# One SBUF block and one store for the end states of an mLSTM and pooling decoder layer

### What does this kernel compute?

```python
hn = rmsnorm(x, g_mix)
proj = jnp.einsum('btd,dc->btc', hn, w_in)            # q, k, v, o, gates, u
...
h_cell, C1, n1, m1 = mlstm_chunkwise(q, k, v, i, f, C0, n0, m0, chunk)   # C: (B, 4, 128, 128)
h_m = head_rmsnorm(h_cell, g_head) * o
u_ext = jnp.concatenate([buf0, u], axis=1)            # 15 carried rows, then the new ones
p = multiscale_pool(u_ext, pos0)                      # windows 2, 4, 8, 16, minus the token
p = jnp.einsum('btgc,gcd->btgd', p, w_pool).reshape(Bx, T, POOL_WIDTH) * pool_scale
x = x + jnp.einsum('btc,cd->btd', concatenate([h_m, p]), w_out)
h2 = rmsnorm(x, g_ffn)
x = x + jnp.einsum('btf,fd->btd', silu(h2 @ w_gate) * (h2 @ w_up), w_down)   # 2816 wide
return x, C1, n1, m1, u_ext[:, -POOL_BUF:]            # then the final rmsnorm of x
```

### Which lines change?

The end states (`C_st`, the copy of the pooling rows `u_end`, `buf_s`, `n_s`, `C_s`) get adjacent columns of one SBUF tensor of 128 rows by 1152 words, and one DRAM output `state_out` of the same shape takes them in one store. `m_end` and `m_s` keep their own stores. GpSimd copies the two pooling buffers into the block (128 x 60 words each); VectorE writes `n_s` and `C_s` there directly. The store waits for all its parts. The host cuts the output into the same ten arrays.

```diff
--- before.py
+++ after.py
@@ -49,6 +49,7 @@
 
 VEC_COLS = (("g_ffn", KT), ("g_final", Q), ("g_head", H), ("pool_scale", G), ("b_tok", 2 * H),
             ("b_row", 1), ("m0", 1), ("n0", H), ("buf", G * BUF))
+STATE_COLS = (("C_end", H * (P + 1)), ("u_end", G * BUF), ("buf_s", G * BUF), ("n_s", H), ("C_s", H * P))
 CONST_COLS = (("ident", P), ("before", P), ("cap", P), ("inv_count", G * N), ("pad", HT * 2 * H), ("run", H * HT), ("quad", NQ), ("fold", Q))
 
 
@@ -61,6 +62,7 @@
 
 
 VEC, NVEC = spans(VEC_COLS)
+STATE, NSTATE = spans(STATE_COLS)
 CONST, NCONST = spans(CONST_COLS)
 
 
@@ -87,7 +89,7 @@
 
 STEPS = {
     "pool_set": "ones_set*2 half_set rows_zeroed first_lo*4 ubuf_first own_xn_lo",
-    "pool_second": "v_tok_one s_decayed win1 win2 win3 win4 h_rstd s_rstd",
+    "pool_second": "v_tok_one s_decayed win1 win2 win3 win4 ends_copied*2 h_rstd s_rstd",
     "act_norm": "tables first_hi*4 own_sq wg_hi*2 own_std own_xn_hi hist_std",
     "act_gates": "gates_rows row_abs row_exp row_ln f_abs f_exp f_ln hist_w g_row em_row s_exp",
     "act_heads": "k_by_tok w_exp h_squared",
@@ -137,13 +139,9 @@
     C_d = inp("state_C", [P, H, P])
     y_d = outp("y", [P, D])
     y_s_d = outp("y_s", [Q, Q])
-    C_end_d = outp("C_end", [P, H, P + 1])
+    state_out_d = outp("state_out", [P, NSTATE])
     m_end_d = outp("m_end", [H, 1])
-    u_end_d = outp("u_end", [P, G, BUF])
-    C_s_d = outp("C_s", [P, H, P])
-    n_s_d = outp("n_s", [P, H])
     m_s_d = outp("m_s", [H, 1])
-    buf_s_d = outp("buf_s", [P, G, BUF])
     rows_d = nc.dram_tensor("rows_between", [H, 2, P], F32).ap()
 
     base = nc.sbuf_base + (-nc.sbuf_base) % 32
@@ -240,12 +238,16 @@
     y_tok = nc.alloc_sbuf_tensor_at("y_tok", [P, D], F32, offset=at[0])
     v_tok = place("v_tok", [P, H, P + 1])
     wv = place("wv", [P, H, P + 1])
-    C_st = place("C_st", [P, H, P + 1])
+    state_out = place("state_out_sb", [P, NSTATE])
+    C_st = state_out[:, STATE["C_end"]].rearrange("p (h v) -> p h v", h=H)
+    u_end = state_out[:, STATE["u_end"]].rearrange("p (g t) -> p g t", g=G)
+    buf_s = state_out[:, STATE["buf_s"]].rearrange("p (g t) -> p g t", g=G)
+    n_s = state_out[:, STATE["n_s"]]
+    C_s = state_out[:, STATE["C_s"]].rearrange("p (h v) -> p h v", h=H)
     g_tok = nc.alloc_sbuf_tensor_at("g_tok", [P, D], F32, offset=at[0])
     h_tok = place("h_tok", [P, H, P])
     h_sq = place("h_sq", [P, H, P])
     s_kv = place("s_kv", [P, H, P])
-    C_s = place("C_s_sb", [P, H, P])
     rg_all = nc.alloc_sbuf_tensor_at("rg_all", [P, H, 2, P], F32, offset=at[0])
     sum_a = place("sum_a", [P, G, E])
     sum_b = place("sum_b", [P, G, E])
@@ -507,21 +509,15 @@
                 load_chunk(j)
 
             sp.wait_ge(*at("state_after"))
-            store(C_end_d, C_st[:])
-            with nc.allow_non_contiguous_dma(reason="a few words per row"):
+            sp.wait_ge(*at("ends_copied"))
+            sp.wait_ge(*at("s_n"))
+            sp.wait_ge(*at("s_C"))
+            store(state_out_d, state_out[:])
+            with nc.allow_non_contiguous_dma(reason="one word per row"):
                 sp.wait_ge(*at("m_scan"))
                 store(m_end_d, m_row[:, P - 1:P])
-                sp.wait_ge(unit_evac, U_O)
-                store(u_end_d, u_fm[:, :, P:P + BUF])
                 sp.wait_ge(*at("s_m"))
                 store(m_s_d, s_row[:, 1:2])
-                sp.wait_ge(*at("ubuf_first"))
-                sp.wait_ge(*at("ubuf_last"))
-                store(buf_s_d, ubuf[:, :, 1:BUF + 1])
-                sp.wait_ge(*at("s_n"))
-                store(n_s_d, s_col[:, 2, :])
-            sp.wait_ge(*at("s_C"))
-            store(C_s_d, C_s[:])
             for j in range(J_POOL + NSLOT, NCH):
                 if j == NCH - FFN_CHUNKS:
                     sp.wait_ge(*at("h_turned"))
@@ -594,6 +590,9 @@
             pool.wait_ge(*at("win3"))
             pool.tensor_tensor(sum_b[:, 3:G, 15:E - 1], sum_a[:, 3:G, 15:E - 1], sum_a[:, 3:G, 7:E - 9], ALU.add)\
                 .then_inc(ev["win4"], 1)
+            pool.tensor_copy(u_end, u_fm[:, :, P:P + BUF]).then_inc(ev["ends_copied"], 1)
+            pool.wait_ge(*at("ubuf_last"))
+            pool.tensor_copy(buf_s, ubuf[:, :, 1:BUF + 1]).then_inc(ev["ends_copied"], 1)
 
 
             pool.wait_ge(*at("h_mean"))
@@ -1044,9 +1043,9 @@
             dve.tensor_tensor(s_col[:, 1, :], vec("n0"), s_bc[:, 1, :], ALU.mult).then_inc(ev["s_nf"], 1)
             dve.wait_ge(*at("s_ki"))
             dve.wait_ge(*at("s_nf"))
-            dve.tensor_tensor(s_col[:, 2, :], s_col[:, 0, :], s_col[:, 1, :], ALU.add).then_inc(ev["s_n"], 1)
+            dve.tensor_tensor(n_s, s_col[:, 0, :], s_col[:, 1, :], ALU.add).then_inc(ev["s_n"], 1)
             dve.wait_ge(*at("s_n"))
-            dve.tensor_tensor(s_col[:, 3, :], s_col[:, 2, :], q_s, ALU.mult).then_inc(ev["s_nq"], 1)
+            dve.tensor_tensor(s_col[:, 3, :], n_s, q_s, ALU.mult).then_inc(ev["s_nq"], 1)
 
             dve.wait_ge(*at("h_squared"))
             dve.tensor_reduce(small[:, 2, :], h_sq[:], AX.X, ALU.add).then_inc(ev["h_ssq"], 1)
@@ -1612,14 +1611,18 @@
...
-    C_end = last["C_end"]
+
+    def kept(result, name):
+        return result["state_out"][:, STATE[name]]
+
+    C_end = kept(last, "C_end").reshape(P, H, P + 1)
...
-    C_sample = np.stack([r["C_s"].transpose(1, 2, 0) for r in res])[None]
-    n_sample = np.stack([r["n_s"].T for r in res])[None]
+    C_sample = np.stack([kept(r, "C_s").reshape(P, H, P).transpose(1, 2, 0) for r in res])[None]
+    n_sample = np.stack([kept(r, "n_s").T for r in res])[None]
...
```

More of the change, by code:

```diff
@@ L1618 @@
     m_prompt = last["m_end"].reshape(1, 1, H)
-    buf_prompt = last["u_end"].transpose(2, 1, 0).reshape(1, 1, BUF, W)
-    C_sample = np.stack([r["C_s"].transpose(1, 2, 0) for r in res])[None]
-    n_sample = np.stack([r["n_s"].T for r in res])[None]
+    buf_prompt = kept(last, "u_end").reshape(P, G, BUF).transpose(2, 1, 0).reshape(1, 1, BUF, W)
+    C_sample = np.stack([kept(r, "C_s").reshape(P, H, P).transpose(1, 2, 0) for r in res])[None]
+    n_sample = np.stack([kept(r, "n_s").T for r in res])[None]
     m_sample = np.stack([r["m_s"].reshape(H) for r in res])[None]
-    buf_sample = np.stack([r["buf_s"].transpose(2, 1, 0).reshape(BUF, W) for r in res])[None]
+    buf_sample = np.stack([kept(r, "buf_s").reshape(P, G, BUF).transpose(2, 1, 0).reshape(BUF, W) for r in res])[None]
     return tuple(np.ascontiguousarray(a) for a in (
```

### What did one profiled run look like?

The page is one execution under the profiler, slowest core; times in us unless marked ns, Lnnn a source line. Parts: engine busy times, 40 slices in busy tenths (PEclk is TensorE's granted clock), DMA queues, the critical chain, the costliest instruction groups (busy, mean ns, idle before and its releaser), DMA issues.

```text
span 273.6 us, 5463 instructions; the slowest of 8 cores (271.5 to 273.6 us)
## 1 busy us (share of the span) xinstructions
PE 264.4 (97%) x1919; PEld 246.7 (90%) x1919; DVE 144.2 (53%) x267; ACT 89.8 (33%) x175; POOL 36.3 (13%) x38
## 2 busy tenths in 40 slices
PE   7699999999999999999999998999999999999993
PEld 7699999999999879999999997999999999999982
DVE  1356517740430448151861166566676766757584
ACT  3476347030423211000323473322323333242244
POOL 2442136330000015101411100000000000000000
PEclk9799999999999999999999999999999999999998
DMA  6999667300199105999999999999999999999102
GB/s 135 282 340 315 224 186 230 87 2 0 44 288 317 43 2 137 193 332 289 335 331 325 53 63 243 343 344 336 335 330 302 315 342 327 326 346 343 43 0 80
DMA packets 19299, 60.92 MB, mean 223 GB/s; under 512 B 3524, under 2 KB 4040, under 8 KB 19272
## 3 DMA queue, kind: packets, MB, share of 16 engines
q1 hardware_dynamic: 18784, 59.51, 73.8%
q10 hardware_dynamic: 488, 1.07, 1.9%
HBM read 59.44 MB, written 1.12 MB: 221 GB/s over the span
## 4 chain that ended last, share of the span: by engine, by line
PE 89%; DVE 2%; DMA 2%; ACT 2%; issue 2%; ACTq 0%; DVEq 0%
PE ps L1288 34%; PE ps L1207 33%; PE ps L1465 10%; PE ps L1427 5%; DMA first<-w_values 2%; PE ps L1358 2%; ACT wd_hi L755 1%; ACT L758 0%; DVE gu L1148 0%; ACT xn2n L783 0%; DVE rstd L1140 0%; PE ps L1216 0%; DVE prod L1150 0%; DVE hid L1157 0%; PE ps L1377 0%
## 5 line engine op out<-in xcount | busy, mean ns | idle before, releaser
L1288 PE MATMUL ps<-kv_hi,xh_mov 128*128 128x512 f32 x336 | 63.3, 326 | 2.1 <-ACT kv_hi L622 2.1
L1288 PEld LDWEIGHTS ps<-kv_hi,xh_mov 128*128 128x128 f32 x336 | 52.8, 193 | 7.3 <-issue 2.4
L1207 PEld LDWEIGHTS ps<-xn2n,more 128*128 128x128 f32 x368 | 42.9, 191 | 2.5 <-issue 1.6
L1207 PE MATMUL ps<-xn2n,more 128*128 128x129 f32 x368 | 43.1, 274 | 1.2 <-DVE hid L1157 1.2
L1288 PE MATMUL ps<-kv_lo,xh_mov 128*128 128x512 f32 x168 | 35.0, 320 | 0.0
L1288 PEld LDWEIGHTS ps<-kv_lo,xh_mov 128*128 128x128 f32 x168 | 27.7, 190 | 2.4
L1207 PEld LDWEIGHTS ps<-xn2n,first 128*128 128x128 f32 x240 | 28.0, 191 | 0.6
L1207 PE MATMUL ps<-xn2n,first 128*128 128x129 f32 x240 | 28.1, 274 | 0.0
L776 ACT ACTIVATE hid_hi<-hid 128x128 fp32r<-128x128 f32 x22 | 6.8, 310 | 48.0 <-DVE hid L1160 46.4
L548 POOL TENSOR_TENSOR xh_mov<-xh_raw,xh_mov 128x1024 fp32r<-128x1024 f32 (+1 forms) x7 | 15.7, 2248 | 24.5 <-ACT xh_mov L629 24.5
L805 DVE SCALAR_TENSOR_TENSOR kv_lo<-first,kv_hi 128x1032 fp32r<-128x1032 f32 (+2 forms) x10 | 11.0, 1106 | 15.0 <-ACT kv_hi L622 14.8
(11 more groups left out here) (262 smaller groups left out, 367.6 us busy)
## 6 DMA issues: line engine op xcount, KB each, us to landing
more<-w_gu SPq DMA_DIRECT2D x24, 512.0 KB, 17.6
first<-w_gu SPq DMA_DIRECT2D x20, 512.0 KB, 17.9
more<-w_down SPq DMA_DIRECT2D x12, 512.0 KB, 18.3
first<-w_down SPq DMA_DIRECT2D x10, 512.0 KB, 17.7
first<-w_quo SPq DMA_DIRECT2D x8, 512.0 KB, 10.3
first<-w_kv SPq DMA_DIRECT2D x7, 516.0 KB, 12.0
more<-w_out SPq DMA_DIRECT2D x7, 512.0 KB, 9.4
xh_raw<-x_hist SPq DMA_DIRECT2D x5, 512.0 KB, 6.4
```

What stands on the lines that cost most here:

```text
L1207: ins = pe.matmul(out, w[:, i, :], mov(k), start=begin and i == 0, stop=end and i == len(ks) - 1)
L1288: ins = pe.matmul(out, tokens(j, x, k), c(w[:, k]), start=first and head, stop=last and w is kv_lo)
```

### How long did it take before?

| | |
|---|---|
| time, median of 3 runs | 294.23 us |
| the three runs | 291.53, 294.23, 314.98 us |
| the profiled execution's own time | 275.12 us |
| its span (slowest core, core 5) | 273.6 us |
| spans of the 8 cores | 271.5 to 273.6 us |
| granted TensorE clock of the 8 cores | 0.991 to 0.998 |
| PE busy | 264.4 us (97%) |
| DVE busy | 144.2 us (53%) |
| ACT busy | 89.8 us (33%) |
| POOL busy | 36.3 us (13%) |
| DMA, main queue | 59.51 MB, 18784 packets, 73.8% of 16 engines' span |
| DMA packets under 512 B | 3524 of 19299 |
| PE's share of the chain that ended last | 89% |

### What was predicted before the run?

TensorE was taken to bound the kernel: 294.23 us less 0 to 1 us. If weights arrive more slowly in timed runs, up to 12 us come back, about 283 us. Weighing the two gave 290 us, range 275 to 297.

### What happened to the run time?

Run time stayed within half a per cent, down by 0.44%.

| | before | after |
|---|---|---|
| median of 16 runs | 277.21 us | 273.94 us |
| fastest and slowest run | 274.12, 314.98 us | 273.51, 315.04 us |
| ratio of after to before, 95% interval | | 0.9956 [0.9935, 0.9977] |
| profiled execution's own time | 275.12 us | 274.32 us |
| its span, slowest core | 273.6 us | 272.7 us |

The kernel became 0.44% faster, some 1.2 us. The interval lies clear of 1, and far inside 2%. The ratio compares undisturbed runs, and so leaves out the changed kernel's 315.04 us, in which four cores had a granted clock of 0.81 to 0.84 and spans of 308.5 to 313.5 us and the other four 271.3 to 272.2 us, the three runs of 291.53 to 314.98 us of the kernel before, which are taken to be of that kind though their clocks are not on record, and whatever else lies over 1.5% above a kernel's fastest (279.13 and 280.35 us before).

A forecast was written before the change was run, and what follows sets the result against it.

The forecast's parts named there:

- The base: Whole kernel: 294.23 us taken as its time before the change, 16 us and more above the profiled execution.
- the bridge: Timed runs: if weights arrive more slowly than in the profile, late stores are on the path; up to 12 us return.
- Of this, nothing lies on the profiled path: FFN steps in the profile: weight loads are late behind the stores, but no gain comes from landing them earlier.
- The ring of 20 slots: Weight loads in the profile: 20 slots cover the late loads, so TensorE's chain has no wait for a load.
- Its sum of 0 to 1 us: Whole kernel: a TensorE-bound run gains 0 to 1 us from 294.23 us.
- The queue time: SyncE's queue, 141.94 to 150.90 us: seven stores hold it 8.96 us, 4.85 us of it issuing the 2 KB normaliser.
- the earlier landing: Weight stream from the down chunk of step 3 on: weights land 8 to 12 us earlier.
- The GpSimd copies: GpSimd: two added copies fall where VectorE and TensorE don't wait for them.
- The rival on the slower side: Output projection: earlier weight loads collide with other cores' traffic, delay 6 to 7 us, 301 us; slower by over 2%: 0.07.

### Why the prediction missed the time, and why the kernel gained 0.4%

- The main cause. The separate stores wrote the two pooling buffers as 1024 runs of 60 bytes and the normaliser as 128 runs of 16 bytes. They jam the core's DMA engines for some 15 us, and behind them sits a 16 KB packet with the next block of TensorE's instructions. The packet came at 155.7 to 157.2 us with the changed kernel and at 164.3 to 168.0 us before. TensorE ran out of instructions on two of eight cores and stood still for 1.50 and 1.23 us; the second is the slowest core. The whole gain is 0.9956 [0.9935, 0.9977], 1.2 us. With the two pooling buffers and the normaliser alone joined, and both states stored apart, the kernel took 0.9943 [0.9912, 0.9973] of before; with the one large store kept and the short runs written beside it, 1.0046 [1.0003, 1.009]. With the short runs doubled and 40 instructions put ahead, the stop moved 40 instructions back in the work, into the middle of a run of matmuls. The Trainium skill, page "Runtime: NRT & Kernel Launch", section "Instruction fetch mechanics", says that programs stream in by blocks of 16 KiB or 256 instructions over a queue of their own, and calls the cost of a boundary mostly hidden. The trace agrees on the block (16,384 bytes, 257 instructions each) and on hiding it where weights alone flow; behind short runs it was not hidden, by up to 1.50 us in the kernel before and 2.33 us with the short runs written beside the one store.
- The base failed. The prediction took 294.23 us, the median of three runs, as what the kernel costs, and forecast 290 us from 275 to 297. The kernel before has a median of 277.21 us over 16 runs, the changed one 273.94 us, 1.06 us under the range. The profile had said so: that execution took 275.12 us at clocks of 0.991 to 0.998.
- The step that failed in the reasoning is the bridge from this: "if weights arrive more slowly in them, the late stores are on the path and up to 12 us come back". It explained the gap of 16 us between timed and profiled runs by weights. The kernel before runs in 274.12 us at best without the profiler, so there is no such gap, and what came back is 1.2 us. A backlog that puts weights on the path does exist, but it took twice the short runs to see it: six of eight cores then waited 1.9 to 4.6 us for weights, the slowest one 4.64 us, and the kernel took 283.32 us.
- "Of this, nothing lies on the profiled path" was right for weights and wrong for the engine. The ring of 20 slots covered the late weights. But PE was busy only 29.22 of the 30 us from 170 to 200 us and 3.56 of the 4 us ahead of them. The prediction had the first number on record and drew nothing from it. Its sum of 0 to 1 us for a run bound by TensorE, for which it gave no source, was mis-sized little: 1.2 us by the ratio, 1.23 us by the stop on the slowest core. That it came close is luck, as the sum had no term for instructions.
- The queue time was right, and the earlier landing was sized too low. SyncE's queue was held 8.96 us by the stores and is held 1.27 us now. The up weights of step 4 were issued at 152.06 us and landed at 172.66 us; now it is 147.18 and 159.20 us, 13.5 us earlier, and the next loads come some 12 us earlier, where 8 to 12 were forecast. The prediction also put 4.85 us of the queue down to the 2 KB normaliser. The long issue isn't that store's own: with each short-run store doubled, the 16-byte store of `m_s`, which came right behind the first two stores of 512 runs, took 2.1 to 4.3 us to issue on the eight cores, against 0.53 us in the kernel before.
- The GpSimd copies were right: 0.24 us each, at 132.4 and 132.6 us, ahead of work that GpSimd started at 133.87 us only because it waited for VectorE.
- The rival on the slower side, earlier loads colliding with the output projection, did not show: PE is busy all of 140 to 150 us in both kernels.

What stays open: whether the runs of 60 or of 16 bytes jam more was not tried. The kernel before also spreads wider (12 of its 16 runs lie between 274.12 and 280.35 us, 15 of the 16 of the changed kernel between 273.51 and 274.76 us). Longer stops would do that: with the short runs put back, a stop of 2.33 us left the core's clock at half for some 3 us, and its span was 275.8 us where the others had 270.7 to 273.2 us. The spans on record look alike: in a second set of runs of the kernel before, those at 277.04 and 277.37 us have one core at 275.4 and 275.8 us and the other seven at 270.5 to 272.8 us, while no core passes 273.1 us in 15 runs of the changed kernel, nor 272.6 us in 12 with the short runs alone joined. But no execution of the kernel before at 277 us or more was traced.

### What carries over to other kernels?

Join outputs of a few words a row in SBUF before they leave, even where TensorE is 97% busy and no weight is late: 1152 short runs cost 8.96 us of queue and a jam of 15 us, and any load behind them pays, the engines' own instructions too. An idle stretch that the profile calls "issue", with a releaser that the code doesn't wait for, is worth a look at the instruction queue's packets. And take the base of a forecast from the time of the profiled execution when three timed runs differ by 8%.

### What did the runs show of the hardware?

- Short runs slow what comes behind them more than themselves. A 60-byte packet took 21 ns (median of 1024, core 5 of the kernel before), but the 2048-byte packets of the decode state behind them took 1044 ns each on average, against 96 ns with the short ones joined (slowest cores). "DMA: Bandwidth & Descriptors" in the Trainium skill, section "Specifications", puts the line at 512 bytes, below which a transfer is a read-modify-write. Here size alone was not the matter: 128 rows of 496 bytes went out with the stream at 256 to 316 GB/s, while 1152 runs of 60 and 16 bytes brought it to 25 GB/s.
- TensorE stopped at the same instruction in every kernel that starved it. In the two kernels with the short runs joined, the block that was late elsewhere started between instructions 2259 and 2311, and with the short runs doubled it started as early as instruction 2214 (151.8 us). When it is asked for is not in the records; an estimate from that earliest start is a slack of at least 277 instructions or some 15 us, which the jam used up.
- A stop of a few microseconds can cost TensorE its clock. With the short runs written beside the one store, TensorE stood still for 2.33 us up to 171.4 us; its granted clock, 1.00 until then, was 0.50 from 172 to 174 us (1.2 GHz of 2.4) and 1.00 again from 175 us. With the short runs doubled and 40 instructions more, it was 0.50 from 170 to 175 us, inside a stop of 8.94 us up to 175.2 us, and 0.56 from 175 to 180 us. But a stop of 3.19 us on another core of that execution had 1.00 throughout, as the stops of 1.23 and 1.50 us had, so the length alone didn't decide it.
